# Banded attention of a two-layer trunk: where TensorE's queue has the probability transposes and the query projection of the other head group

**Trace summary.** How to read it: one execution, slowest core, us unless ns; L and a number is a source line. 1 busy time by engine, 2 the same in 40 slices (tenths; PEclk the granted TensorE clock), 3 DMA queues, 4 the chain that set the end, 5 groups by cost and what they waited for, 6 DMA issues and landing times. The chain is left out here.

```text
span 2928.1 us, 47656 instructions
## 1 busy us (share of the span) xinstructions
PE 2769.6 (95%) x19305; PEld 2634.5 (90%) x19305; DVE 1329.0 (45%) x2421; ACT 983.8 (34%) x1994; POOL 133.8 (5%) x107
## 2 busy tenths in 40 slices
PE   6999888899999999999999997889999999999997
PEld 5999767798999999999989996777989999999997
DVE  3236766616433333333461477665183333333335
ACT  4215755625222112211242266555251122111222
POOL 0000011102000000000010001111100000000000
PEclk8999999999999999999999999999999999999999
DMA  8200032132111111111323002221221111111121
GB/s 303 73 33 32 30 117 77 58 132 89 58 58 43 57 58 57 57 58 58 114 70 102 19 16 88 88 75 59 108 74 53 51 50 43 43 43 43 43 88 60
DMA packets 139500, 203.25 MB, mean 69 GB/s; under 512 B 8416, under 2 KB 94480, under 8 KB 138832
## 3 DMA queue, kind: packets, MB, share of 16 engines
q1 hardware_dynamic: 139360, 201.27, 20.1%
HBM read 170.45 MB, written 31.00 MB: 69 GB/s over the span
## 5 line engine op out<-in xcount | busy, mean ns | idle before, releaser
L1685 PE MATMUL ps<-hh,wh 128*128 128x352 f32 x2112 | 692.8, 328 | 15.1 <-DVE wl L1173 11.0
L1687 PE MATMUL ps<-hh,wl 128*128 128x352 f32 x2112 | 681.8, 323 | 0.0
L1686 PE MATMUL ps<-hl,wh 128*128 128x352 f32 x2112 | 680.2, 322 | 0.0
L1685 PE MATMUL ps<-uh,wh 128*128 128x352 f32 x1536 | 500.2, 326 | 4.1 <-DVE modn L1637 2.6
L1687 PE MATMUL ps<-uh,wl 128*128 128x352 f32 x1536 | 493.1, 321 | 0.0
L1686 PE MATMUL ps<-ul,wh 128*128 128x352 f32 x1536 | 493.1, 321 | 0.0
L1685 PEld LDWEIGHTS ps<-hh,wh 128*128 128x128 f32 x2112 | 398.5, 189 | 21.3 <-DVE wl L1173 11.0
L1686 PEld LDWEIGHTS ps<-hl,wh 128*128 128x128 f32 x2112 | 399.9, 189 | 1.3
L1687 PEld LDWEIGHTS ps<-hh,wl 128*128 128x128 f32 x2112 | 398.7, 189 | 0.0
L645 ACT ACTIVATE wh<-raw 128x2048 fp32r<-128x2048 f32 (+1 forms) x86 | 164.4, 1911 | 580.1 <-PE ps L2106 579.2
L1650 DVE TENSOR_TENSOR y<-ps,y 128x352 f32<-128x352 f32 x336 | 172.9, 522 | 351.9 <-PE ps L1687 351.6
(11 more groups left out here) (288 smaller groups left out, 4012.5 us busy)
## 6 DMA issues: line engine op xcount, KB each, us to landing
ada_v<-w_ada SPq DMA_DIRECT2D x32, 1024.0 KB, 6.3
raw<-w_up SPq DMA_DIRECT2D x32, 1024.0 KB, 5.3
raw<-w_down SPq DMA_DIRECT2D x32, 1024.0 KB, 5.0
raw<-w_in SPq DMA_DIRECT2D x12, 1024.0 KB, 7.0
x_kept<-xr SPq DMA_DIRECT2D x6, 1408.0 KB, 9.4
xf<-x_kept SPq DMA_DIRECT2D x2, 4224.0 KB, 13.2
x_kept<-xf SPq DMA_DIRECT2D x6, 1408.0 KB, 5.7
xr<-x_kept SPq DMA_DIRECT2D x2, 4224.0 KB, 13.6
```

The costliest lines, as they stand in the source:

```text
L1685: pe.matmul(out, w_hi, m_hi, start=start and k == 0, stop=False)
L1686: pe.matmul(out, w_hi, m_lo, start=False, stop=False)
L1687: return pe.matmul(out, w_lo, m_hi, start=False, stop=stop and k == nk - 1)
```

**Timings so far.**

| | before |
|---|---|
| median of 3 runs | 2927.61 us |
| profiled execution, its own time | 2929.84 us |
| span of that execution | 2928.1 us |
| TensorE matmuls busy | 2769.6 us, 95% |
| VectorE busy | 1329.0 us, 45% |
| ScalarE busy | 983.8 us, 34% |
| DMA, mean over the span | 69 GB/s |

**Reference program.**

```python
q_s, k_s, v_s, q_f, k_f, v_f, fg = jnp.split(jnp.dot(h, w_in), SPLITS, axis=-1)
# group A, per query chunk over a band of keys
s = einsum(q, band of k) * SCALE           # scores
m = maximum(max(s), sink); p = exp(s - m)
p = p / (sum(p) + exp(sink - m))
o = einsum(p, band of v)                   # products
# group B uses q_f, k_f, v_f, later
```

**Change tried.** In a round the first four slices of the query projection's group stood between the scores and the transposes, the other four behind the transposes. Now all eight stand behind the transposes (in round 0 also behind the scores of step 2). Nothing is added or removed; all other engines' programs stay as they are.

```diff
                     if w in (14, 15):
                         pe.wait_ge(sm("s_exp"), l * 16 + w + 1)
                         fox_scores(0, w - 14, True)
-                    if w + 1 < NQF:
-                        q_slices(w + 1, 0, KT // 2)
                     if 0 <= w < 16:
                         p_transposes(w)
                     if w == 0:
                         scores(2)
                         pe.wait_ge(sm("f_lo"), 2 * (l + 1))
                         pe.wait_ge(sm("ko_ev"), (l + 1) * (TT + 1))
                     if w + 1 < NQF:
-                        q_slices(w + 1, KT // 2, KT)
+                        q_slices(w + 1, 0, KT)
                     if 0 <= w - 1 < 16:
                         products(w - 1)
```

**Forecast.** TensorE was taken as the limit of the eleven rounds (76.63 of 79.00 us busy). Cost about 3 us a layer against gain 1 to 2, net some 1.2 us a layer, 2.4 us in two: 2930 us, range 2925 to 2935.

**Outcome.** Run time stayed within half a per cent, up by 0.49%.

The kernel after the change takes 2943.69 us (median of 5 runs, 2941.34 to 2944.83); the kernel before, in the 5 runs beside it, 2928.83 us. The ratio is 1.0049 with a 95% interval of 1.0035 to 1.0064: 14.9 us slower, where 2.4 us were forecast.

A forecast was written before the change was run, and what follows sets the result against it.

The forecast's parts named there:

- the same matmuls run: Banded stage, eleven rounds a layer: TensorE runs the same matmuls before and after, only their order differs.
- ScalarE's wait for the transposes: Banded stage: 17.3 us in ten rounds, mostly moving to the projection group's end; little gained, as ScalarE is not the limit.
- the idle time of round 5: Round 5: VectorE, held by two splits, ends the remainder at 304.64 us; about 1.7 us of TensorE idle opens.
- the cost: Banded stage: TensorE idle where the half group had covered the remainder of the step before; about 3 us a layer.
- one split extra: Rounds where VectorE has one more split: estimated cost 0.7 us each, twice; plain rounds cost nothing.
- The gain: Banded stage: transposes come about 1.9 us earlier, little of ScalarE's wait is won; 1 to 2 us a layer.

The follow-up runs named there:

- the first filling: The changed kernel with 18 unused matmuls of 128 columns ahead of the transposes of step 7 (round 7); 2945.3 us, ratio 1.0052 to the kernel before.

**Why the prediction was wrong.**

The forecast was 2930 us (2925 to 2935), no difference that matters. The kernel took 2943.69 us, 14.9 us more than before.

**The main cause.** The transposes of a step must wait until VectorE has taken the remainder (the low part) of the step before out of the same banks. In five of the eleven rounds VectorE's program has a split of weights, keys or values ahead of that remainder, so it comes late, and half a group of the query projection (1.9 us of TensorE's time) in front of the transposes had covered the delay. Without it TensorE idles: its waits for the remainder at the transposes grew from 8.1 to 20.1 us over both layers, 12.0 us, and the banded stage from 118.2 and 118.6 us to 126.2 and 126.4 us. With the new order in those five rounds alone the kernel took 2942.83 us, with it in the other six alone 2929.28 us. With the whole change, but VectorE's remainder put ahead of the splits, it took 2924.0 us.

**What was right.** That the same matmuls run; that ScalarE's wait for the transposes would mostly move to the end of the projection group (17.3 to 6.0 us, and 3.4 to 20.3 us) and win little; and the idle time of round 5, where VectorE works on two splits: forecast at 1.7 us for that reason, measured at 1.70 us.

**The step that failed** is the cost: "about 3 us a layer", made of 1.7 us in round 5, 0.7 us "where VectorE has one split extra", twice, and nothing elsewhere. The waits of the transposes measured 0.91, 1.70, 2.91, 0.42 and 1.05 us in rounds 2, 5, 7, 8 and 10, 7.0 us a layer, where only 1.0 us had been there before. There are five such rounds, not three, and the four besides round 5 cost 4.3 us more than before, where twice 0.7 us was forecast. In three of them the delay is of another kind: VectorE doesn't work ahead of the remainder, it idles in front of the split, for 3.99, 3.25 and 1.98 us in rounds 7, 8 and 10. In round 7, the worst, the split of the keys waits for ScalarE, whose evacuation, weight copy and key copy (0.47, 1.06 and 1.28 us) all stand behind the end of the projection group. The forecast counted how long the splits take, not when they may start. The trace of before told it: TensorE waited 1.0 us for the remainder in that very round, with the half group in front. Where a cover is already too short, taking away 1.9 us of it costs the full 1.9 us, and that is what came (1.0 to 2.91 us).

**What was left out** is the clock. Behind the 2.91 us of idle time TensorE's granted clock fell to 0.50 for 3.4 us, while the next projection group ran. With 11 unused matmuls added in that stretch the clock stayed at 1.00 there, and the transposes of step 8 followed those of step 7 after 8.14 instead of 9.68 us (2942.22 us for the whole kernel, too near to 2943.69 us to tell apart): 1.5 us a layer at that point, of which 0.3 us (layer 0) and 1.0 us (layer 1) were left at the end of the stage. The Trainium skill says in "TensorE: Matmul & The Clock Gate", section "What's actually happening", that the clock has two states, an idle one at half of the busy one; the trace agrees (1.00, and 0.50 inside the fall).

**The gain** of 1 to 2 us a layer did not come with the change alone. With VectorE's remainder put ahead of the splits the stage was 1.3 and 1.4 us shorter than before; with that move alone, in the old order of TensorE's queue, it was not shorter (118.4 and 118.7 us). The new order was thus worth about that much where no split stood ahead of the remainder. That kernel is 5 us faster than the one before, and 2.7 us of it are in the stages; where the rest arose was not traced.

**What the sum leaves open.** The two stages lost 15.9 us: 12.0 us are idle time at the transposes, 1.3 to 3.0 us the lower clock behind the 2.91 us. The rest, 0.9 to 2.6 us, was not tested apart: smaller waits, and a second fall of the clock in the last rounds (0.71 from 355 to 360 us, where it read 1.00 before). The program lost 1.0 us less than the stages; behind them a wait of 2.1 us for a transfer became waits of 1.3 us, which goes that way and does not show all of it.

**What to carry to other kernels.**

A block of independent work between two dependent steps is cover, and its worth is read from how late the awaited instruction can be, in its own engine's program: list what stands ahead of it there and what each of those waits for, rather than how busy that engine is. If a wait for that instruction shows in the trace even with the cover in place, taking cover away costs its whole length in that round, as it did here in round 7 (1.0 to 2.91 us). If work is to be moved forward, move first what the awaited instruction stands behind: the same change of TensorE's queue cost 14.9 us with VectorE's old order and won 5 us with the new one. The Trainium skill asks for this in "Perfetto Trace Analysis", section "Optimization Strategy": find the gap, find the instruction that ends it, and make that start sooner; here that took the gaps from 20.1 to 4.1 us.

**What the runs showed of the hardware.**

One idle stretch of 2.91 us, in a stage in which TensorE is otherwise busy nearly all the time, was followed by 3.4 us at half the granted clock in both layers; the idle stretches of 1.70 us and less ahead of it were not. The fall came 1.1 us (layer 0) and 1.3 us (layer 1) after the idle time had ended; the eight transposes and the first matmul of the next group ran at 1.00 in between. With 2.5 us of unused matmuls in that stretch the clock stayed full. These matmuls, fp32 of 128 columns, took 0.22 us each back to back, while the transposes of the same shape took about 0.13 us each (8 in 1.06 us): that made the first filling too long. In the trace each of these matmuls has two rows (36 for 18), each transpose one.
